# Rotation tables stored in halves, and three loads moved to earlier stages

### What does this kernel compute?

```python
hn = rms_norm(h, norm_mix[0])
proj = hn @ w_in
q, k, v, rest = jnp.split(proj, [NA_WIDTH, 2 * NA_WIDTH, 3 * NA_WIDTH], axis=-1)
...
s_grid = jnp.einsum('brqhd,brkhd->bhrqk', qg, kb).astype(f32) * scale + bias[None]
...
# S5, layer 1: powers of exp(lambda * step), which depend on weights alone
mag = jnp.exp(lr * step)
ab_re, ab_im = mag * jnp.cos(li * step), mag * jnp.sin(li * step)
```

### What was edited?

Two query/key tiles are loaded in the setup stage instead of at the start of the projection stage; `w_v` is then the second load of the projection stage. The first bias matrix, which the attention stage loaded first, is loaded behind the last query/key tile. The store of the rotation tables is cut into three parts that SyncE issues between the copies of the values; ScalarE makes the reversed copies ahead of the value tiles and the negated copy behind the second value tile. The same bytes are moved as before.

```diff
@@ setup_phase
                 sp.dma_start(core.hT[:], dram["hT"]).then_inc(loaded[0], 16)
                 sp.dma_start(core.gains[:], dram["gains"]).then_inc(loaded[1], 16)
+                for j in range(2):
+                    load_qk(core, sp, qkv_ring, qkv_loaded, j)
@@ projection_phase
                 tables.load(sp)
-                for j in range(n_tiles):
-                    if j >= 2:
-                        sp.wait_ge(multiplied, 1 + j - 1)
-                    sp.dma_start(ring[:, j % 2], core.dram["w_qk"][j // 2, :, j % 2]).then_inc(loaded[j % 2], 16)
-                    if j == 1:
-                        sp.dma_start(w[:], core.dram["w_v"]).then_inc(w_loaded, 16)
+                sp.dma_start(w[:], core.dram["w_v"]).then_inc(w_loaded, 16)
+                for j in range(2, n_tiles):
+                    sp.wait_ge(multiplied, 1 + j - 1)
+                    load_qk(core, sp, ring, loaded, j)
+                sp.dma_start(bias0[:], core.dram["bias"][0]).then_inc(bias0_loaded, 16)
                 tables.store(sp)
-                for t in range(3):
+
+                def shift(t):
                     sp.wait_ge(v_drained, 1 + t + 2)
                     sp.dma_start(values[0:64, 4 + t], values[64:128, t]).then_inc(shifted, 16)
                     sp.dma_start(values[64:128, 4 + t], values[0:64, t + 1]).then_inc(shifted, 16)
-                tables.store_turns(sp)
+
+                tables.store_turns_one(sp)
+                shift(0)
+                tables.store_turns_zero(sp)
+                shift(1)
+                tables.store_minus_zero(sp)
+                shift(2)
+                tables.wait_stored(sp)
                 sp.wait_ge(shifted, 1 + 6 * 16)
@@ projection_phase, ScalarE
+                tables.reverse_one(act)
                 for n, t in enumerate(tiles):
                     count = N_META if t == V_META else P
                     act.wait_ge(v_multiplied, 1 + n + 1)
                     nc.scalar.copy(values[0:count, t], acc_v[n % 2][0:count, :]).then_inc(v_drained, 1)
-                    if n == 0:
-                        tables.reverse_one(act)
-                tables.negate_one(act)
+                    if n == 1:
+                        tables.negate_one(act)
@@ attention_phase
-                load_bias(0)
                 sp.dma_start(mu[:, 0], core.dram["mu"]).then_inc(s["mu_loaded"], 16)
                 pairs.load(sp)
                 load_bias(1)
@@ S5Tables
-        put(0, 1, self.back[:, 0])
-        put(2, 1, self.back[:, 1])
+    def store_turns_one(self, sp):
+        sp.wait_ge(self.reversed_one, 1 + 2)
+        self.put(sp, 0, 1, self.back[:, 0])
+        self.put(sp, 2, 1, self.back[:, 1])
         sp.wait_ge(self.reversed_zero, 1 + 1)
-        put(1, 1, self.minus[:, S5_GP:])
+        self.put(sp, 1, 1, self.minus[:, S5_GP:])
+
+    def store_turns_zero(self, sp):
         sp.wait_ge(self.doubled, 1 + 2)
-        put(0, 0, self.turn[:, 0, 0:S5_GP])
-        put(2, 0, self.turn[:, 1, 0:S5_GP])
+        self.put(sp, 0, 0, self.turn[:, 0, 0:S5_GP])
+        self.put(sp, 2, 0, self.turn[:, 1, 0:S5_GP])
+
+    def store_minus_zero(self, sp):
         sp.wait_ge(self.reversed_one, 1 + 3)
-        put(1, 0, self.minus[:, 0:S5_GP])
+        self.put(sp, 1, 0, self.minus[:, 0:S5_GP])
```

More of the change, by code:

```diff
@@ L101, in restart, with setup_phase @@
         self.n = 0
-def setup_phase(core):
+def setup_phase(core, qkv_ring, qkv_loaded):
     nc, dram = core.nc, core.dram
@@ L210, with projection_phase @@
 V_META = 7
-def projection_phase(core, hn, qk, values):
+def projection_phase(core, hn, qk, values, ring, loaded, bias0, bias0_loaded):
     nc = core.nc
@@ L221, in projection_phase @@
     with Phase(core, "qkv") as ph:
-        ring = ph.sb("ring", [P, 2, SLOTS, P])
         w = ph.sb("w", [P, SLOTS, NA_WIDTH])
@@ L226, in projection_phase @@
         acc_v = [ph.ps(f"acc_v{u}", [P, 512]) for u in range(2)]
-        loaded = [ph.sem(f"loaded{u}") for u in range(2)]
         w_loaded, multiplied, drained, v_multiplied, v_drained, shifted = (
@@ L250, in _ @@
                 for j in range(n_tiles):
-                    pe.wait_ge(loaded[j % 2], 1 + 16 * (j // 2) + 16)
+                    pe.wait_ge(loaded[j % 2], 16 * (j // 2) + 16)
                     if j >= 2:
@@ L294, in _, with load_qk, attention_phase @@
                 tables.double(dve)
+def load_qk(core, engine, ring, loaded, j):
+    engine.dma_start(ring[:, j % 2], core.dram["w_qk"][j // 2, :, j % 2]).then_inc(loaded[j % 2], 16)
 MIX_PAIRS = range(0, 32)
-def attention_phase(core, hn, qk, values, mix, rk, v_pad, low):
+def attention_phase(core, hn, qk, values, mix, rk, v_pad, low, bias0, bias0_loaded):
     nc = core.nc
@@ L318, in attention_phase @@
     with Phase(core, "att") as ph:
-        bias = [ph.sb(f"bias{x}", [P, 3, 2, n_keys]) for x in range(2)]
+        bias = [bias0, ph.sb("bias1", [P, 3, 2, n_keys])]
         scores = ph.sb("scores", [P, 2, n_keys])
@@ L338, in attention_phase @@
         s = {n: ph.sem(n) for n in names}
-        bias_loaded = [ph.sem(f"bias_loaded{x}") for x in range(2)]
+        bias1_loaded = ph.sem("bias1_loaded")
         loaded = [ph.sem(f"loaded{u}") for u in range(3)]
@@ L358, in load_bias @@
                         sp.wait_ge(s["biased"], 1 + per_pair * (i - 1))
-                    sp.dma_start(bias[i % 2][:], core.dram["bias"][i]).then_inc(bias_loaded[i % 2], 16)
-                load_bias(0)
+                    sp.dma_start(bias[i % 2][:], core.dram["bias"][i]).then_inc(bias1_loaded if i % 2 else bias0_loaded, 16)
                 sp.dma_start(mu[:, 0], core.dram["mu"]).then_inc(s["mu_loaded"], 16)
@@ L443, in _ @@
                 done = 0
-                pe.wait_ge(bias_loaded[0], 1 + 16)
+                pe.wait_ge(bias0_loaded, 16)
                 score(0)
@@ L467, in add_bias @@
                     if n % per_pair == 0:
-                        dve.wait_ge(bias_loaded[i % 2], 1 + 16 * (i // 2) + 16)
+                        dve.wait_ge(bias1_loaded if i % 2 else bias0_loaded, i % 2 + 16 * (i // 2) + 16)
                     dve.wait_ge(s["scored"], 1 + n + 1)
@@ L2299, in reverse_zero, with put, wait_stored @@
             .then_inc(self.reversed_zero, 1)
-    def store_turns(self, sp):
+    def put(self, sp, kind, d, value):
         half = S5_SPAN // 2
-        def put(kind, d, src):
-            dst = self.core.s5_turns[:, :, kind, half * d:half * (d + 1)].rearrange("u p x -> p u x")
-            sp.dma_start(dst, src.rearrange("p (u x) m -> p u (x m)", x=2)).then_inc(self.turns_stored, 16)
+        dst = self.core.s5_turns[:, :, kind, half * d:half * (d + 1)].rearrange("u p x -> p u x")
+        sp.dma_start(dst, value.rearrange("p (u x) m -> p u (x m)", x=2)).then_inc(self.turns_stored, 16)
+    def store_turns_one(self, sp):
         sp.wait_ge(self.reversed_one, 1 + 2)
-        put(0, 1, self.back[:, 0])
-        put(2, 1, self.back[:, 1])
+        self.put(sp, 0, 1, self.back[:, 0])
+        self.put(sp, 2, 1, self.back[:, 1])
         sp.wait_ge(self.reversed_zero, 1 + 1)
-        put(1, 1, self.minus[:, S5_GP:])
+        self.put(sp, 1, 1, self.minus[:, S5_GP:])
+    def store_turns_zero(self, sp):
         sp.wait_ge(self.doubled, 1 + 2)
-        put(0, 0, self.turn[:, 0, 0:S5_GP])
-        put(2, 0, self.turn[:, 1, 0:S5_GP])
+        self.put(sp, 0, 0, self.turn[:, 0, 0:S5_GP])
+        self.put(sp, 2, 0, self.turn[:, 1, 0:S5_GP])
+    def store_minus_zero(self, sp):
         sp.wait_ge(self.reversed_one, 1 + 3)
-        put(1, 0, self.minus[:, 0:S5_GP])
+        self.put(sp, 1, 0, self.minus[:, 0:S5_GP])
+    def wait_stored(self, sp):
         sp.wait_ge(self.turns_stored, 1 + 6 * 16)
@@ L2950, in build_program @@
     core.x_fetched = [nc.alloc_semaphore(f"moe{layer}_x_fetched") for layer in range(2)]
+    qkv_loaded = [nc.alloc_semaphore(f"qkv_loaded{u}") for u in range(2)]
+    bias0_loaded = nc.alloc_semaphore("bias0_loaded")
     out_loaded, glu_loaded = ([nc.alloc_semaphore(f"{n}_loaded{u}") for u in range(3)] for n in ("out", "glu"))
     states = [P, SLOTS, N_TOK]
-    setup_phase(core)
     with ExitStack() as mixed:
         projected = ExitStack()
-        with nc.sbuf_tensor("hn0", states, F32) as hn:
+        with nc.sbuf_tensor("hn0", states, F32) as hn, \
+                nc.sbuf_tensor("bias0", [P, 3, 2, N_META + 2 * P], F32) as bias0:
+            in_qkv = ExitStack()
+            qkv_ring = in_qkv.enter_context(nc.sbuf_tensor("qkv_ring", [P, 2, SLOTS, P], F32, side="right"))
+            setup_phase(core, qkv_ring, qkv_loaded)
             norm_phase(core, 0, hn, by_column=True)
@@ L2960, in build_program @@
                     nc.sbuf_tensor("values", [P, 8, NA_WIDTH], F32) as values:
-                projection_phase(core, hn, qk, values)
+                projection_phase(core, hn, qk, values, qkv_ring, qkv_loaded, bias0, bias0_loaded)
+                in_qkv.close()
```

(2 more changed lines are left out.)

### Where does the old version spend its time?

The page is one execution under the profiler, slowest core; times in us unless marked ns, Lnnn a source line. Parts: engine busy times, 40 slices in busy tenths (PEclk is TensorE's granted clock), DMA queues, the critical chain, the costliest instruction groups (busy, mean ns, idle before and its releaser), DMA issues. The chain is left out here.

```text
span 2335.5 us, 40038 instructions
## 1 busy us (share of the span) xinstructions
PE 1863.9 (80%) x16276; PEld 1179.1 (50%) x16276; DVE 813.7 (35%) x1666; ACT 428.1 (18%) x982; POOL 186.9 (8%) x248
## 2 busy tenths in 40 slices
PE   3938999769999894887888886578967878878865
PEld 3716777449999672333333334457853333333323
DVE  5906888364444203111111113783022111111114
ACT  1103444542222112000000001332120000000001
POOL 0200000134333000000000002000000000000010
PEclk7968999759999897899989998898987999899987
DMA  2273443100000153999999994583525999999991
GB/s 102 77 188 147 141 141 113 30 9 4 4 4 4 62 235 115 376 423 423 422 421 421 423 423 176 203 288 111 188 89 193 425 421 422 420 423 424 421 418 54
DMA packets 121948, 548.20 MB, mean 235 GB/s; under 512 B 10960, under 2 KB 33488, under 8 KB 104784
## 3 DMA queue, kind: packets, MB, share of 16 engines
q1 hardware_dynamic: 107712, 495.07, 53.6%
q10 hardware_dynamic: 7056, 25.69, 2.9%
q0 software_dynamic: 7040, 25.43, 2.8%
HBM read 493.90 MB, written 51.48 MB: 234 GB/s over the span
## 5 line engine op out<-in xcount | busy, mean ns | idle before, releaser
L1899 PE MATMUL exp_ps_up<-moe_ring,exp_x 128*64 128x512 f32 x2048 | 508.7, 654 | 110.7 <-issue 106.9
L1899 PEld LDWEIGHTS exp_ps_up<-moe_ring,exp_x 128*64 128x64 f32 x2048 | 178.8, 150 | 413.0 <-issue 412.9
L1909 PE MATMUL exp_ps_y<-moe_ring,exp_hidden_t 128*64 128x512 f32 x1024 | 246.0, 635 | 64.1 <-DMA moe_ring<-in_moe_w 50.5
L1823 ACT ACT_TABLE_LOAD x30 | 38.5, 1283 | 899.5 <-PE exp_ps_up L1899 899.5
L1909 PEld LDWEIGHTS exp_ps_y<-moe_ring,exp_hidden_t 128*64 128x64 f32 x1024 | 87.9, 146 | 200.6 <-issue 200.3
L1740 DVE TENSOR_TENSOR exp_hidden<-exp_ps_up,exp_hidden 128x512 f32<-128x512 f32 x32 | 22.1, 692 | 331.5 <-PE exp_ps_up L1899 331.5
L1788 POOL DMA_INDIRECT exp_x_rows<-token_rows,exp_index x32 | 30.4, 948 | 1158.8 <-DVE exp_index L1673 1158.8
L2784 PE MATMUL glu_acc<-hn,glu_ring 128*128 128x264 f32 x512 | 117.9, 392 | 4.0 <-PEq L83 4.0
L1755 DVE COPY exp_y_rows<-exp_ps_y 128x512 f32<-128x512 f32 x60 | 38.7, 687 | 226.4 <-PE exp_ps_y L1909 226.4
L2784 PEld LDWEIGHTS glu_acc<-hn,glu_ring 128*128 128x128 f32 x512 | 98.5, 194 | 21.2 <-issue 4.1
L439 PE MATMUL att_acc<-hn,att_ring 128*128 128x272 f32 (+1 forms) x448 | 105.6, 389 | 0.0
(11 more groups left out here) (449 smaller groups left out, 2857.2 us busy)
## 6 DMA issues: line engine op xcount, KB each, us to landing
moe_ring<-in_moe_w SPq DMA_DIRECT2D x192, 2048.0 KB, 20.0
expert_rows<-exp_y_rows ACTq DMA_DIRECT2D x30, 512.0 KB, 10.2
s_f_rows<-att_f SPq DMA_DIRECT2D x32, 256.0 KB, 2.1
s_g_rows<-att_g_t SPq DMA_DIRECT2D x32, 256.0 KB, 2.1
s_g_t<-s_g_rows SPq DMA_DIRECT2D x16, 512.0 KB, 7.0
s_f<-s_f_rows SPq DMA_DIRECT2D x16, 512.0 KB, 7.1
glu_ring<-in_w_glu SPq DMA_DIRECT2D x16, 512.0 KB, 4.4
att_ring<-in_w_rw ACTq DMA_DIRECT2D x14, 512.0 KB, 3.7
```

The source lines that it names most:

```text
L1823: nc.scalar.activation(hidden[:, :], ps_1[0:2 * CAP, :], ACT.Silu).then_inc(s["silued"], 1)
L1899: last = nc.tensor.matmul(ps_up[j][mine, :], x[:, k, mine], ring[:, u, j, 512 * k:512 * (k + 1)], start=(k == 0), stop=(k == SLOTS - 1))
L1909: last = nc.tensor.matmul(ps_y[h][mine, :], hidden_t[:, f, mine], ring[:, u, 2, at:at + 512], start=(f == 0), stop=(f == FF_TILES - 1))
```

### How fast was the old version?

| what | value |
|---|---|
| time, median of 3 runs | 2339.1 us (2335.88 to 2340.35) |
| time of the profiled execution | 2337.3 us |
| span of the profile | 2335.5 us |
| busy share PE / DVE / ACT / POOL | 80% / 35% / 18% / 8% |
| SyncE issues the first load of the projection stage | 37.3 us |
| VectorE begins the S5 tables | 39.2 us |
| GpSimd begins the negated copy of direction 1 (its half of the doubling is done) | 98.6 us, for 5.66 us |
| ScalarE's two reversed copies of direction 1 | 109.3 us, 1.97 us each |
| first issue of the attention stage | 164.6 us |
| attention stage from 183 to 400 us: PE busy, granted clock | 206.56 us, 0.98 |
| median from issue to landing: `qkv_ring` 512 KB / `w_v` 2048 KB / `att_bias` 816 KB / `att_c` 1536 KB | 3.6 / 9.7 / 11.8 / 16.2 us |

### What was expected?

The prediction took rotation-table stores to end the projection stage and VectorE's wait for table c to bound attention's start: 26.3 + 2.2 = 28.5 us off 2339.1 gives 2310.6, predicted as 2311 us, 8 times in 10 between 2304 and 2320.

### What happened to the run time?

Change in run time: -1.2%.

The change made the kernel faster: 2311.5 us (median of 4 runs, 2310.17 to 2312.03) against 2339.7 us beside it, a ratio of 0.988 with a 95% interval of 0.9863 to 0.9898. A second measurement of both kernels, in a later session, gave 2308.4 against 2333.4 us, 0.9892 (0.9875 to 0.9908). So the gain is 28.2 us once and 25.1 us once; the spans of the two profiles differ by 2335.5 - 2309.4 = 26.1 us.

What follows compares the result with a forecast made beforehand.

Steps and rivals of the forecast that it cites:

- That the stage was ended by the stores and not by TensorE: Projection stage's end: six rotation-table stores take 30.7 us, about 25 us of that behind all other work; TensorE's last copy-out is 136.9 us.
- That three stores hide beside the value tiles and three stay behind the doubling, which takes 26.3 us off the path: Projection stage: three stores go from about 102.5 us, three after 119.9 us; end at about 135.5 instead of 161.8 us.
- That TensorE's start 4.7 us earlier is off the path: Projection stage: TensorE starts its tiles at about 37.5 instead of 42.2 us and ends near 132 us, off the path.
- That the early bias brings 2.2 us, since VectorE waits for the table c behind it: Attention's start: VectorE stands until 183.3 us for table c; taking 816 KB out ahead at 375 GB/s brings 2.2 us.
- That the barriers between the stages hand both gains on whole: Between stages: barriers hand on both gains, 26.3 us from the stores and 2.2 us from the bias, together 28.5 us.
- That the clock could turn it to the other side, by 37 us at a granted 0.83: TensorE between 183 and 400 us: 0.83 granted instead of 0.98 costs 37 us, time 2348 us; slower overall given 0.015.

### Why was the prediction right?

The main cause of the gain is shown: six stores of rotation tables, 6.5 MB, were issued one behind the other behind the copies of the values, and for some 25 us TensorE and VectorE had nothing to do but wait for them. With the stores spread and ScalarE's copies for them moved, but all loads where they had been, the kernel gained 24.2 of the 25 to 28 us of the whole change. Point by point:

- *That the stage was ended by the stores and not by TensorE.* Right. SyncE had stored until 161.8 us while ScalarE's last copy was out at 136.9 us. One more store of the same size, added to the changed kernel, moved attention's first issue by 5.2 us. With the two early tiles loaded late again, TensorE started 5.4 us later and that issue came at 139.30 us, between the 139.68 and 137.95 us of the changed kernel's two traces.
- *That three stores hide beside the value tiles and three stay behind the doubling, which takes 26.3 us off the path.* Right in kind, 1.4 us too large for the first trace: attention's first issue came 24.9 us earlier. The first three were through by 118 us, as forecast, and the doubling ended at 119.7 us where 119.9 had been forecast. The transfers behind it took 17.1 us instead of half of 30.7. Two things were left out of that half. Four value copies of 128 KB each now stand in the same queue, 0.5 MB beside the 3.2 MB of the stores, which at 218 GB/s would be 2.4 us by estimate; the last wait of the stage is for one of them. And the second group has a start and an end of its own in which little moves (before the change 0 GB/s from 161 to 162 us), which do not halve with the bytes. The windows of the kernel after show first the pause behind the first group and then this start and end (columns: us, busy of PE, PEld, DVE, ACT, POOL with counts, granted clock, DMA share, GB/s):

```profile
118.00:119.00 1.00, 1.00 (x4) 0.52 (x3) 0.97 (x4) 0.00 (x0) 0.00 (x0) 1.00 0.01 2
119.80:121.00 1.20, 1.20 (x5) 0.48 (x4) 0.00 (x0) 1.20 (x1) 0.00 (x0) 1.00 0.19 58
136.00:137.00 1.00, 0.00 (x0) 0.00 (x0) 0.00 (x0) 0.00 (x0) 0.00 (x0) 0.50 0.01 2
```

How the missing 1.8 us divides between the two is not shown, and a second trace of the same kernel needed 15.0 us and had its first issue at 137.95 us.
- *That TensorE's start 4.7 us earlier is off the path.* Right, but not by much: it started 5.2 us earlier, at 36.96 us. With those two tiles put back alone, ScalarE's last value copy was out at 136.6 us and SyncE through at 135.8 us, so TensorE's chain had just become the later one; attention began at most 1.4 us later (139.30 against 137.95 us). The earlier start is worth more only where the stores stand behind the value tiles: with the stores put back and the early loads kept, the kernel gained 6.3 us.
- *That the early bias brings 2.2 us, since VectorE waits for the table c behind it.* Right, with 1.9 us measured (c was the fifth of six loads in SyncE's queue, counting a table of 7 KB, and not the fourth of five): the stretch from attention's first issue to VectorE's first table work fell from 18.7 to 16.9 us, and was 18.8 us with the bias alone put back. TensorE's own wait for the bias, until 170.53 us before and 144.93 us with the bias put back, ends some 13 us before VectorE's wait for c and is off the path.
- *That the barriers between the stages hand both gains on whole.* This step missed by a little: 26.7 us had been gained at VectorE's first table work, and attention then took 246.8 us where it had taken 245.0. The stages behind it came out 1.1 us shorter in sum, so the spans differ by 26.1 us. That the time of 2311.5 us met the forecast of 2311 so closely is partly chance: the second measurement gave 2308.4 us, and equal work behind this point took 2148.1 to 2156.2 us in the eight traces.
- *That the clock could turn it to the other side, by 37 us at a granted 0.83.* It did not: from VectorE's first table work to the next stage the granted clock was 0.98 before and 0.97 after. The 1.8 us that attention lost go with that difference. The stretch from 100 to 150 us behind VectorE's first table work, in the kernel before and then in the kernel after (columns as above):

```profile
283.30:333.30 50.00, 47.11 (x305) 35.28 (x303) 41.34 (x84) 25.06 (x77) 0.00 (x0) 1.00 0.43 144
```

```profile
256.60:306.60 50.00, 47.64 (x303) 35.65 (x301) 40.60 (x82) 23.92 (x72) 0.00 (x0) 0.97 0.42 140
```

VectorE did 40.60 instead of 41.34 us of work in these 50 us, at a granted clock of TensorE of 0.97 instead of 1.00. Over the eight traces it goes together as well: where the granted clock of this stretch was 1.00, attention took 245.0 to 246.4 us (the 246.4 with 0.97 in the 50 us ahead of it), at 0.97 it took 246.4 and 246.8, and at 0.93, with the two tiles put back, 248.6 us. Why it fell in some and not in others is not shown.

### What carries over to other kernels?

Where a stage ends in a wait for stores, look first at how early their data existed: here the copies of the first half had been ready at 111.16 + 1.97 = 113.1 us and were first stored 18 us later, because the issuing queue takes its instructions in program order and other waits stood ahead. Work that ends at a barrier is worth moving only along the chain that ends last; the other loads that were moved with it gave 1.9 us and at most 1.4 us. With the stores left where they had been, the same loads let the first store go 5.0 us earlier. When several parts are changed at once, measure the stage boundary and not the sum of the parts: the stores alone moved it by 26.1 us and the loads alone by 8.0 us, and both together by 24.9 and 26.7 us in two traces.

### What did the runs show of the hardware?

A value copy of 128 KB cost SyncE 0.46 to 0.60 us of its queue when no stores were under way, and 4.06 us when it was issued 2.5 us behind two stores of 1056 KB. So in this trace an issue itself stood in SyncE's way when much was queued, and program order on that queue had a price beyond its waits.

The stores were slow for their size. The transfers of the kernel before from 131 to 162 us:

```profile
DMA packets 12544, 6.75 MB, mean 218 GB/s; under 512 B 128, under 2 KB 12416, under 8 KB 12544
```

The counts run up to each size. That is 538 bytes per packet, while the loads of attention's start ran at 375 GB/s at a similar share of busy DMA engines. The Trainium skill, "DMA: Bandwidth & Descriptors", section "Specifications", puts the smallest transfer that reaches line rate at 512 B. This case's trace does not bear that out for stores from the chip's buffer to memory: nearly all these packets are above 512 B, and in the stretches of these stores the engines, busy nearly all along, moved 201 to 251 GB/s. The direction alone is not what holds them there. The kernel's last store, of the result, also goes from the chip's buffer to memory, in packets of 2048 bytes, and from 2330 to 2334 us of the kernel before it ran so:

```profile
DMA packets 752, 1.54 MB, mean 385 GB/s; under 512 B 0, under 2 KB 0, under 8 KB 752
```

That leaves the size of the packets as the likely cause. No run here changes it alone, so this is not shown.

The six stores took 30.7 us in the trace of the kernel before and 27.5 us in that of the kernel with the stores put back, and the last three with the value copies 17.1 and 15.0 us in two traces of the changed kernel. On these numbers such a term can't be forecast closer than 2 to 3 us from one trace.
